# Moving the gate and output products of two row groups between the attention's score tiles

### What is the reference?

```python
h = rms_norm(x, g_norm_mix) * (1 + scale_m) + shift_m
q_a, kv_a, k_rope, conv_in, gate_logits = split(h @ w_in)        # 256, 128, 32, 1024, 2048 columns
# branch A: 8 heads, 96 columns of q and k, 64 of v, no mask
p   = softmax(q @ k.T / sqrt(96));  y_a = (p @ v) @ w_attn_o     # 512 -> 1024
# branch B: GLU, depthwise convolution of width 31, LayerNorm over 512 channels
z   = silu(layer_norm(depthwise_conv(u * sigmoid(u_gate))))
y_b = z @ w_conv_out                                             # 512 -> 1024
g_a, g_b = split(gate_logits)                                    # 1024 columns each
merged = sigmoid(g_a) * y_a + sigmoid(g_b) * y_b
x = x + gate_m * (merged @ w_out)
h2 = rms_norm(x, g_norm_ffn) * (1 + scale_f) + shift_f
x = x + gate_f * ((silu(h2 @ w_gate) * (h2 @ w_up)) @ w_down)    # 2816 wide
out = rms_norm(x, g_final)
```

### Which lines change?

- After 45 score steps of three tiles, steps of two and three tiles alternate (196 steps in place of 171). This leaves bank 5 free, and banks 5, 6 and 7 rotate between the values' product and the other small products.
- The 384 gate and output products of groups 0 and 1 run in pieces of a few matmuls inside these later steps, at a rate of 1.2 matmuls for each score tile, less what query heads and transposes take there. Their weights are loaded once for each group and not once for both (48 loads). Tanh and VectorE's products of them run there too.
- The LayerNorm of the convolution is spread over score tiles 20 to 96, and its Tanh (8 of 128x1024) and product run with it, in the three-tile steps. The transfers that put the result in place are all issued by SyncE.
- The modulation vectors come in 16 parts of two blocks within the first eight heads, in place of 8 parts of four from head 15 on.
- x1 and m2T change places in one buffer; six of the eight loads of x for the output projection are issued during the attention.

```diff
-NTR = (NKT + 2) // 3
-FILL = (6, 7)
+WIDE = 45
+NTR = WIDE + 2 * ((NKT - 3 * WIDE) // 5) + ((NKT - 3 * WIDE) % 5 + 2) // 3
+RATE = 1.2
...
+def start_of(n):
+
+    m = n - WIDE
+    return 3 * n if m <= 0 else 3 * WIDE + 5 * (m // 2) + 2 * (m % 2)
+
+
 def tiles_of(n):
 
-    return range(3 * n, min(3 * n + 3, NKT))
+    return range(start_of(n), min(start_of(n + 1), NKT))
...
+    def gate_weights(self, g, c):
+
+        self.weight(("ga+", g, c), self.full(("ga", g, c)))
+        self.weight(("wab+", g, c), None)
+        self.weight(("gb+", g, c), None)
+        self.gates.append((g, c))
...
+    side = {"ready": {6: 0, 7: 0}, "values": None, "open": None, "at": 0}
+
+    def idle_bank():
+
+        return min((n, b) for b, n in side["ready"].items() if b not in (side["values"], side["open"]))
+
+    def next_head_lacks_a_bank(n):
+
+        begins = [m for m in (n, n + 1) if any(j % 16 == 0 for j in tiles_of(m))]
+        b = idle_bank()[1]
+        rest = [r for x, r in side["ready"].items() if x not in (b, side["values"])]
+        return bool(begins) and min(rest) > begins[0]
...
+        t.use(label, bank_of(banks) if banks else side_bank(False))
+        if not banks:
+            t.attention.add(label)
...
+    def piece(label, k0, k1, nk):
+
+        kind, g, c = label
+        if k0 == 0:
+            t.attention.add(label)
+            t.use(label, side_bank(False))
+            side["open"] = t.bank[label][0]
+            if kind == "ga":
+                t.gate_weights(g, c)
+            if kind in ("ga", "gb"):
+                fills[(kind, "t")] = t.ring("q", label, NT)
+        t.order.append(("pc", label, k0, k1))
+        if k1 < nk:
+            return
+        side["ready"][side["open"]] = side["at"] + (2 if nk == 8 else 1)
+        side["open"] = None
+        t.order.append(label)
+        if kind == "gb":
+            t.rings["w"][-1] = t.full(label)
+        if kind == "wco":
+            t.rings["w"][-2] = t.full(label)
+            t.mt[label] = t.up("mt")
+            for x in ("ga", "gb"):
+                t.ends("q", fills[(x, "t")], t.mt[label])
...
-    def gates_apart(a, b):
-
-        for c in range(8):
-            late(("ga", a, c), [("ga", 0, c), ("wa", 0, c)])
-            late(("wao", a, c))
...
-        if h == 0:
-            gates_apart(a, b)
...
+            if h == 0 and c == 0:
+                atom(("tr", NG - 1, 3), LAST)
...
-    parts = [("zn", j, i) for j in range(8) for i in range(3)]
-    for i, part in enumerate(parts):
-        put(1 + i // 2, 4 if i % 2 == 0 else 13, part)
...
+    for j in range(8):
+        for step, part in ((0, ("zn", j, 0)), (3, ("zn", j, 1)), (6, ("zn", j, 2)), (10, ("zt", j)), (13, ("zy", j))):
+            put(0, 20 + 10 * j + step, part)
...
-    for i in range(8):
-        put(15 + 2 * i, 14, ("mods", i + 1))
+    for i in range(16):
+        put(i // 2, 19 if i % 2 else 14, ("mods", i + 1))
...
+    queue = [((kind, g, c), 0, nk) for g in range(2) for c in range(8) for kind, nk in (("ga", 8), ("wao", 4), ("gb", 8), ("wco", 4))]
+    t.rings["q"] = [("zsl", 8)] * NT
+    budget = 0
...
+        budget += RATE * len(tiles_of(n)) if n >= WIDE else 0
+        for label in at.get(n, []):
+            atom(label, None)
+            budget -= {"qh": 2, "tr": 1}.get(label[0], 0) if n >= WIDE else 0
+        while queue and budget >= 1:
+            label, k, nk = queue[0]
+            take = min(nk - k, int(budget))
+            if k == 0 and budget < 6 and (idle_bank()[0] > n or next_head_lacks_a_bank(n)):
+                break
+            piece(label, k, k + take, nk)
+            budget -= take
+            queue[0] = (label, k + take, nk)
+            if k + take == nk:
+                queue.pop(0)
         for j in tiles_of(n):
             if j % 16 == 0:
-                t.use(("pvh", j // 16), 6 + j // 16 % 2)
+                t.use(("pvh", j // 16), side_bank(True))
...
-    x1 = U1f[:, 0:8192].rearrange("p (c n) -> p c n", c=8)
-    m2T = U1[:, 16384:24576].rearrange("p (c n) -> p c n", c=8)
+    x1 = U1f[:, 4096:12288].rearrange("p (c n) -> p c n", c=8)
+    m2T = U1[:, 0:8192].rearrange("p (c n) -> p c n", c=8)
...
-    KVf = KV.bitcast(F32)
-    part = [KVf[:, i * 4096:(i + 1) * 4096].rearrange("p (c n) -> p c n", c=8) for i in range(2)]
-    tz = KVf[:, 8192:9216].rearrange("p (k n) -> p k n", k=2)
+    tz = tta[:, GT:3 * GT].rearrange("p (k n) -> p k n", k=2)
...
+                    if h == 0 and c == 6:
+                        e.wait_ge(s["S"], NTR)
...
+            for g, c in T.gates:
+                load(("ga+", g, c), wgt_d[2 * c])
+                load(("wab+", g, c), wab_d[c])
+                load(("gb+", g, c), wgt_d[2 * c + 1])
...
+                if label in T.attention:
+                    if b == 5:
+                        e.wait_ge(s["exp"], WIDE - 1)
...
-                    m = e.matmul(bank(3 * (n % 2) + j - 3 * n), kT[:, hd, kt * 128:(kt + 1) * 128], qT[:, hd, :], start=True, stop=True)
+                    m = e.matmul(bank(3 * (n % 2) + j - start_of(n)), kT[:, hd, kt * 128:(kt + 1) * 128], qT[:, hd, :], start=True, stop=True)
...
+            def gate_piece(label, k0, k1):
+
+                kind, g, c = label
+                b = T.bank[label][0]
+                if k0 == 0:
+                    begin(label)
+                    if kind == "wao" and c == 0:
+                        need(T.free(("tr", g, 3)))
+                    if kind == "wco" and g == 0 and c == 0:
+                        e.wait_ge(s["zsda"], 64 * 16)
+                slot, landed, _ = T.slot[(kind if kind in ("ga", "gb") else "wab") + "+", g, c]
+                if k0 == 0:
+                    e.wait_ge(s[landed[0]], landed[1])
+                w = wr[slot][:, 4:8, :] if kind == "wco" else wr[slot]
+                rhs = h(g) if kind in ("ga", "gb") else [aoT[:, g, i, :] if kind == "wao" else zs[:, i, gcol(g)] for i in range(4)]
+                for k in range(k0, k1):
+                    m = e.matmul(bank(b), w[:, k, :], rhs[k], start=(k == 0), stop=(k == len(rhs) - 1))
+                if k1 == len(rhs):
+                    m.then_inc(s["fl%d" % b], 1)
...
                     if g == 0:
-                        e.wait_ge(s["pv"], NKT)
+                        e.wait_ge(s["cma"], 15)
                     e.activation(out=tz, in_=zc[:, 2 * g:2 * g + 2, :], func=AF.Tanh).then_inc(s["zt"], 1)
-                    if g:
-                        back(g - 1)
...
-                    i = T.tile[("p", first)][0]
-                    apart = part[g % 2][:, label[2], :]
-                    e.scalar_tensor_tensor(out=apart if kind == "wao" and g < 2 else tp[i], in0=tp[i], scalar=1.0, in1=bank(T.bank[label][0]),
+                    ring = "q" if g < 2 else "p"
+                    i = T.tile[(ring, first)][0]
+                    e.scalar_tensor_tensor(out=tp[i], in0=tp[i], scalar=1.0, in1=bank(T.bank[label][0]),
                                            op0=ALU.add, op1=ALU.mult).then_inc(done(label), 1)
```

More of the change, by code:

```diff
@@ L51, with group_of @@
 LATE = ("tr", "ga", "gb", "wao", "wco", "wo", "g", "u", "d", "st1", "st2")
+def start_of(n):
+    m = n - WIDE
+    return 3 * n if m <= 0 else 3 * WIDE + 5 * (m // 2) + 2 * (m % 2)
 def tiles_of(n):
-    return range(3 * n, min(3 * n + 3, NKT))
+    return range(start_of(n), min(start_of(n + 1), NKT))
+def group_of(j):
+    return [n for n in range(NTR) if j in tiles_of(n)][0]
 class Table:
@@ L77, in __init__ @@
         self.back = None
+        self.gates = []
+        self.attention = set()
     def up(self, sem, by=1):
@@ L238, in front_order @@
         t.weight(("qa", 0, i), None)
-    t.rings["w"] += [None, None]
+    t.rings["w"] += [None, ("xh", 32)]
     for c in range(8):
@@ L379, in bank_of, with side_bank @@
         return b
+    side = {"ready": {6: 0, 7: 0}, "values": None, "open": None, "at": 0}
[6 more added lines that the diff above has]
+        return bool(begins) and min(rest) > begins[0]
+    def side_bank(values, lag=1):
+        b = idle_bank()[1]
+        if values:
+            if side["values"]:
+                side["ready"][side["values"]] = side["at"] + 1
+            side["values"] = b
+        else:
+            side["ready"][b] = side["at"] + lag
+        return b
     def atom(label, banks):
@@ L386, in atom @@
             return
-        t.use(label, bank_of(banks))
-        if label == ("qh", 1, NH - 1):
-            t.rings["w"][3] = t.full(label)
+        t.use(label, bank_of(banks) if banks else side_bank(False))
+        if not banks:
+            t.attention.add(label)
         if label == ("tr", NG - 1, 3):
@@ L392, in atom @@
         if kind == "mods":
-            for j in range(12 + 4 * g, 16 + 4 * g):
+            for j in range(14 + 2 * g, 16 + 2 * g):
                 t.weight(("mod", j), t.up("mod"))
+    def piece(label, k0, k1, nk):
[21 more added lines that the diff above has]
+                t.ends("q", fills[(x, "t")], t.mt[label])
```

(91 more changed lines are left out.)

### Where does the old version spend its time?

How to read it: one execution, slowest core, us unless ns; L and a number is a source line. 1 busy time by engine, 2 the same in 40 slices (tenths; PEclk the granted TensorE clock), 3 DMA queues, 4 the chain that set the end, 5 groups by cost and what they waited for, 6 DMA issues and landing times.

```text
span 1129.8 us, 20230 instructions; the slowest of 8 cores (1125.9 to 1129.8 us)
## 1 busy us (share of the span) xinstructions
PE 1046.7 (93%) x6869; PEld 509.7 (45%) x6869; DVE 494.6 (44%) x765; ACT 514.7 (46%) x608; POOL 233.2 (21%) x379
## 2 busy tenths in 40 slices
PE   1499999899999999999999999999999999999993
PEld 0244444555555554444444444444444444444441
DVE  5438867455322223454733443115544734333114
ACT  2467674999999995324611111113223611111112
POOL 1117410000011112214311111342113411111331
PEclk9999999999999999999999999999999999999997
DMA  8996130000055447994675554458993575554416
GB/s 158 186 173 156 42 61 10 2 1 2 11 76 77 64 73 112 176 197 64 84 101 76 76 77 64 68 82 129 193 209 58 75 103 77 78 77 64 68 31 149
DMA packets 69328, 101.16 MB, mean 90 GB/s; under 512 B 20976, under 2 KB 28656, under 8 KB 69232
## 3 DMA queue, kind: packets, MB, share of 16 engines
q0 software_dynamic: 41024, 68.99, 42.3%
q1 hardware_dynamic: 23168, 29.05, 11.0%
q10 hardware_dynamic: 5040, 1.84, 0.8%
HBM read 153.21 MB, written 8.39 MB: 143 GB/s over the span
## 4 chain that ended last, share of the span: by engine, by line
PE 84%; ACT 9%; DMA 4%; issue 2%; DVE 0%; SPq 0%; POOL 0%; POOLq 0%; ACTq 0%; DVEq 0%
PE psb L1143 25%; PE psb L899 21%; PE psb L1156 13%; PE psb L1030 7%; PE psb L966 5%; DMA KV<-w_ada_c 3%; ACT U L1258 3%; PE psb L1010 3%; PE psb L1054 3%; ACT xha L1258 3%; ACT sqa L1258 2%; PE psb L1083 2%; PE psb L931 1%; DMA U<-x_t 1%; PE psb L904 1%
## 5 line engine op out<-in xcount | busy, mean ns | idle before, releaser
L1030 PE MATMUL psb<-U,KV 128*128 128x512 bf16 x512 | 138.0, 377 | 20.4 <-ACT sqa L1258 6.6
L1143 PE MATMUL psb<-U,KV 128*128 128x512 bf16 x640 | 139.4, 379 | 0.0
L1188 ACT ACTIVATE tt<-psb 128x512 f32<-128x512 f32 x93 | 55.1, 596 | 183.4 <-PE psb L1143 116.8
L1562 DVE SCALAR_TENSOR_TENSOR U<-psb,small,U 128x512 f32<-128x512 f32 x64 | 48.0, 750 | 148.7 <-PE psb L1156 124.6
L1143 PEld LDWEIGHTS psb<-U,KV 128*128 128x128 bf16 x640 | 62.6, 98 | 75.5
L1143 PE MATMUL psb<-U,wr 128*128 128x512 bf16 x432 | 94.5, 379 | 0.0
L1258 ACT ACTIVATE U<-psb 128x1536 bf16<-128x1536 f32 x57 | 84.4, 1480 | 2.8 <-PE psb L1054 2.5
L1258 ACT ACTIVATE xha<-psb 128x1536 bf16<-128x1536 f32 x57 | 84.4, 1480 | 2.3 <-PE psb L1054 1.9
L1258 ACT ACTIVATE sqa<-psb 128x1536 bf16<-128x1536 f32 (+1 forms) x57 | 84.0, 1474 | 1.2 <-PE psb L1054 1.1
L1188 ACT ACTIVATE wq<-psb 128x512 f32<-128x512 f32 x50 | 29.6, 597 | 113.0 <-PE psb L1143 74.3
L1300 ACT ACTIVATE U<-U 128x512 bf16<-128x512 f32 x32 | 20.1, 629 | 130.5 <-DVE U L1562 130.5
(11 more groups left out here) (206 smaller groups left out, 1581.7 us busy)
## 6 DMA issues: line engine op xcount, KB each, us to landing
KV<-w_gu_c POOLq DMA_DIRECT2D x44, 256.0 KB, 4.7
U<-x_t SPq DMA_DIRECT2D x32, 256.0 KB, 8.1
wr<-w_ada_c POOLq DMA_DIRECT2D x32, 256.0 KB, 7.4
U<-x_t SPq DMA_DIRECT2D x16, 512.0 KB, 20.9
out<-U SPq DMA_DIRECT2D x29, 256.0 KB, 7.8
wr<-w_gu_c POOLq DMA_DIRECT2D x28, 256.0 KB, 4.6
KV<-w_ada_c POOLq DMA_DIRECT2D x4, 1024.0 KB, 32.4
KV<-w_gate_c POOLq DMA_DIRECT2D x16, 256.0 KB, 8.0
```

What stands on the lines that cost most here:

```text
L1030: m = e.matmul(bank(3 * (n % 2) + j - 3 * n), kT[:, hd, kt * 128:(kt + 1) * 128], qT[:, hd, :], start=True, stop=True)
L1143: m = e.matmul(bank(b), w[:, k, :], m2T[:, k, hcol(g)], start=(k == 0), stop=(k == 7))
L1188: e.activation(out=tiles[i], in_=bank(T.bank[label][0]), func=AF.Tanh, scale=0.5).then_inc(s[sem], 1)
L1562: e.scalar_tensor_tensor(out=x1[:, c, hcol(g)], in0=bank(T.bank[label][0]), scalar=ghT[:, col:col + 1], in1=x1[:, c, hcol(g)], op0=ALU.mul ...
```

### How fast was the old version?

| | us |
|---|---|
| median of 3 runs | 1131.32 (1129.26 to 1131.84) |
| the profiled execution: its time | 1131.39 |
| span of its slowest core (1125.9 to 1129.8 over the cores) | 1129.8 |
| TensorE (matmul) busy | 1046.7 (93%) |
| ScalarE busy | 514.7 (46%) |
| VectorE busy | 494.6 (44%) |
| GpSimd busy | 233.2 (21%) |
| granted TensorE clock, mean of each core | 0.993 to 0.995 |

### Faster or slower?

The edit cost 2.1% of the run time.

The changed kernel takes 1166.16 us in the median of four runs (1153.4 to 1183.5); two of the four fell into a state in which cores show a lower granted clock, so the ratio goes by the other two, 1153.4 and 1156.13 us: 1.021 of the kernel before, with a 95% interval of 1.0179 to 1.024. The profiled execution took 1153.4 us; the spans of its cores lie between 1139.6 and 1151.8 us at clocks of 0.982 to 0.984, where 0.993 to 0.995 was granted before.

What follows compares the result with a forecast made beforehand. It took ScalarE to bound the first 45 steps, to 268 us, and TensorE the next 228 us, ending the attention near 496 us against 514 us. 18 - 4 = 14 us gained gave about 1117 us; predicted 1118 us, range 1105 to 1132.

Steps and rivals of the forecast that it cites:

- The first 45 steps stay bound by ScalarE and end at 268 us: Start of the attention: about 62 us as before, plus eight Tanh of about 1 us and a few us more.
- A table load adds to the first steps: First 45 score steps: a ScalarE table load, counted with VectorE's LayerNorm and 32 weight loads as a few us.
- 228 us from there to the output projection, set by TensorE's work: Later attention steps: TensorE needs 132 us for tiles, 83 us for gates, about 13 us for query heads and transposes.
- 2 to 5 us given back at the start of the output projection: End of the attention: output weights and the last loads of x arrive together, costing 2 to 5 us.
- The strongest other way: Later 151 steps: pieces, Tanh and score steps wait for one another, 23 us in all, about 1140 us; slower given 0.14.

### Why was the prediction wrong?

**The main cause.** VectorE's product behind each Tanh of the SiLU stood too early in VectorE's order. With that product put four score tiles later, and nothing else changed, the kernel took 1133.66 us in place of 1153.4 to 1156.1: 20 to 22 of the 23 to 26 us that the change had cost against 1130.53. The forecast had been 1118 us.

The damage began in the first 45 score steps, which hold none of the moved gates and became 24.5 us longer (279.3 against 254.8 us to the 46th Exp). In them VectorE stood for 12.2 us at the head of its queue until a Tanh was done, with the short operations behind it that free the bank which TensorE needed for its next small product. TensorE stood for 17.7 us by such waits, of which the kernel before had none, and ScalarE for 15.3 us for scores, where it had been 0.6. With the product placed later these three became 1.3, 5.5 and 2.7 us, and the 46th Exp came at 267.6 us: 11.7 of the 24.5 us are this knot. The other 12.8 are mostly ScalarE's own new work.

Both new loads feed the knot. With the modulation pairs left out the kernel took 1129.81 us, with LayerNorm and Tanh left out 1130.75 us; to the 46th Exp the first still lost 11.9 us and the second 7.9, so that 4.7 of the 24.5 us need both. The modulation pairs alone, moved in the kernel before, cost 1.7 us (1132.22 against 1130.53).

Point by point:

- *The first 45 steps stay bound by ScalarE and end at 268 us.* This step failed first: they ended at 279.3 us, with ScalarE standing for 15.3 us for scores. The prediction added up engine times (eight Tanh, a table load, denser VectorE work), and as a sum that was right: with the product placed later they ended at 267.6 us. It did not ask in which order VectorE meets its waits, nor how many banks the small products have while the scores hold six and the values one.
- *A table load adds to the first steps.* Right: the trace has one load, of 1.28 us at 212.06 us, and no other in the attention, with 40 Tanh between the Exp behind it. The Trainium skill, "ScalarE: Activation LUTs", section "Table sets: the hidden batching unit", has exp and tanh in one set; this trace agrees.
- *228 us from there to the output projection, set by TensorE's work.* The work was right and the time was not: it took 250.4 us. With the modulation pairs left out the stage took 239.5 us on the slowest core, 11.9 us of that in waits of TensorE, which leaves 227.6 us. These waits are nearly all for banks that ScalarE or VectorE had not yet emptied and for the last two Exp; the sum of the forecast held none. The other 11 us (250.4 - 239.5) come from the stretch right after the 46th Exp: its first five steps took 17.3 us in place of 6.8 in the run without the pairs. There the weights of the first gate came 5.0 us late on the slowest core (5.0 to 8.2 over the cores), beside six loads of x at a DMA share of 0.95, and the granted clock was 0.73. With the product placed later such waits were at most 1.3 us on any core; why the weights came late in the one and not in the other was not tested by itself.
- *2 to 5 us given back at the start of the output projection.* Right in size: 4.9 us. TensorE waited there for output weights (4.6 us on the slowest core), and the clock in the 30.6 us from there was 0.89. With the modulation pairs left out, two cores without this wait took 612.5 and 613.1 us from there to the end, and the slowest core, which had it, 620.9 us.
- *The strongest other way: waits where the later steps meet, 0.15 us in each of 151, 23 us in all, about 1140 us.* Half of it came: 11.9 us of such waits, where the modulation pairs were left out. But they alone would not have made the kernel slower, as the later steps still took 8.4 us less than before; the loss was in the steps before them, which it did not name.

The sum of the misses, from the 1117 us that the terms of the forecast made: 11 us in the first steps, 22 us in the later ones and 1 us more at the end give 1151 us. The profiled execution took 1153.4 us; the rest has no term here.

**Where the expected gain went.** Even with that knot undone the move is worth nothing here: 1133.66 us against 1130.53. With the product later, the stage with the gates takes 15.9 us less than before (242.9 against 258.8); moving the modulation pairs alone in the kernel before had already given that stage 5.0 us (253.8). But the first steps take 12.8 us more (267.6 against 254.8). On the slowest cores ScalarE is busy there for 71.5 of 76.2 us, where it had been for 61.9 of 62.9: 9.7 us more are its own work, eight Tanh and the table load, and the rest is waits. Another 1.7 us were lost behind the start of the output projection (615.8 against 614.1); what is left of 1.4 us does not show on the slowest core. Before, the Tanh of the SiLU ran beside gate products that kept TensorE busy for all of 83.09 us, so there it held up nothing.

Not tried: the SiLU in the later steps, where TensorE has the work and ScalarE the room, at the price of banks for the gate products.

### What carries over to other kernels?

Adding engine times finds which engine could set the pace, and not whether one does. For each engine that works in order, ask what stands at the head of its queue with a wait of its own and what stands behind it that another engine needs: here a 0.15 us sum that frees a bank held TensorE for 3.13 us, as it stood behind a wait of 2.24 us and two operations of 1.22 us. Before work is moved off a stretch in which another engine is full, ask what it cost there; if nothing, the move has to pay for its new place.

### What did the runs show of the hardware?

The granted clock was lower where TensorE had stood: 0.91 over the first steps of the changed kernel, 0.73 in the 19.3 us that hold the 5.0 us wait for gate weights, and 0.81 in the 18 us that hold a 5.2 us wait for output weights, where full stretches had 1.00. Cut closer, the changed kernel's clock (the last number but two) at the end of the wait for gate weights and just behind it, and in the long stretch that follows:

```profile
288.60:295.20 6.60, 4.69 (x29) 2.42 (x30) 0.69 (x1) 1.45 (x1) 0.00 (x0) 0.50 1.06 242
296.00:500.00 204.00, 192.32 (x1973) 105.97 (x2008) 60.86 (x112) 168.72 (x156) 22.23 (x42) 1.00 0.35 57
```

0.50 and 1.00 of full speed are the two levels, 1.2 and 2.4 GHz. A gate matmul of 512 columns took up to 631 ns to its end, and 379 in the median. The core with the 5.2 us wait took 7.8 us more to the end than one without it. The Trainium skill, "TensorE: Matmul & The Clock Gate", section "What's actually happening", says that the throttled clock of 1.2 GHz is the default and that activity releases it to 2.4 GHz; the traces agree with those two levels.
